# Local attention and DeltaNet inputs staggered by steps, four-tile norms formed jointly, last branch's gates beside the state chain

### Which function is being tuned?

```python
h = rmsnorm(x, mix_norm_g)
(gla_q, ..., att_q, att_k, att_v, gdn_q, gdn_k, gdn_v, gdn_z, gdn_a, gdn_b, merge) = split(h @ w_in)
o_gla = gla_mixer(...)                       # gated linear attention
o_att = chunk_band_attention(att_q, att_k, att_v, att_rel_bias)   # 8 heads of 64, softmax with a bias
# gated DeltaNet, 4 heads of 128, chunks of 64:
qkv = silu(causal_conv4(concat([gdn_q, gdn_k, gdn_v])))
q, k = l2norm(q) * 128 ** -0.5, l2norm(k)    # t * rsqrt(sum(t * t) + 1e-6), per head
#   u, w by a triangular solve; then for each of 8 chunks, one after the other:
#   v_new = u - w @ state;  o = (q * exp(g)) @ state + attn_qk @ v_new
#   state = state * exp(g_last) + (k * decay).T @ v_new
o_gdn = o * rsqrt(mean(o * o) + 1e-6) * norm_g * silu(gdn_z)      # per head
y = sum over branches b of sigmoid(merge_b) * (o_b @ w_branch_b)
x = x + y @ w_out                            # then a feed-forward layer
```

### What was edited?

The attention's steps are staggered: the scores of a step are formed three steps ahead, the values of a step one step later, and its score, transpose and output banks are apart. The 16 DeltaNet input tiles have their product, copy, convolution, Silu and square in successive turns, and are advanced 1.7 filler steps per attention step, with three filler steps per tile. The l2 norms of four tiles are formed jointly: each tile's sum goes to 32 rows of one bank, one square root and one reciprocal serve four tiles, and a matmul against a column of the identity spreads each row back to 128 partitions. The four head norms of the DeltaNet output are formed in the same way. The gate products of branch 2 move from behind the head norms into the filler of the state chain, at two filler steps per chain step.

```diff
-RINGS = {"lin": (0, 1, 2, 3), "mat": (4, 5, 6, 7), "rot": (5, 6, 7), "out": (4,)}
+RINGS = {"lin": (0, 1, 2, 3), "mat": (4, 5, 6, 7), "att": (5, 6), "turn": (7,), "out": (4,)}
...
-        fill = self.pe_gdn_inputs(e, U, um, range(16))
-        pump(self.pe_attention(e), fill, 1.05)
+        fill = self.pe_gdn_inputs(e, U, um)
+        pump(self.pe_attention(e), fill, 1.7)
         drain(fill)
         self.pe_meet(e, "met2")
         fill = self.pe_merge(e, U, um, [(0, 40), (1, 28)])
         pump(self.pe_gdn(e), fill, 1.0)
+        fill = itertools.chain(fill, self.pe_last_gates(e, U, um))
+        pump(self.pe_gdn_states(e), fill, 2.0)
         drain(fill)
+        self.pe_gdn_norms(e)
         self.pe_meet(e, "met3")
-        drain(self.pe_merge(e, U, um, [(2, 52)]))
+        for f in range(KD):
+            drain(self.pe_product(e, "lin", ("mb", 2, f), "w_branch_gdn_2", f, lambda k: t(52 + k),
+                                  lambda k: self.branch_ready(2), range(4)))
...
-        def l2_norm(k):
-            bank = self.pe_take(e, "lin", "l2", k)
-            e.wait_ge(*self.AC.at("l2sq", k))
-            e.matmul(bank, self.c("one"), sq, start=True, stop=True).then_inc(PE.sem, PE.mark("l2", k))
-        for k in tiles:
-            yield from self.pe_product(e, "lin", ("gd", k), "w_in_2", 28 + k, U, um)
-            if 1 <= k <= 7:
-                l2_norm(k - 1)
-            yield
...
+        for k in range(16 + 3):
+            if k < 16:
+                yield from self.pe_product(e, "lin", ("gd", k), "w_in_2", 28 + k, U, um)
+            yield
+            if k in (7, 11):
+                g = (k - 7) // 4
+                bank = self.pe_take(e, "lin", "l2_sums", g)
+                for j in range(4):
+                    e.wait_ge(*AC.at("l2sq", 4 * g + j))
+                    last = e.matmul(bank[32 * j:32 * j + 32, :], self.c("one")[:, 0:32], SQ[4 * g + j], start=True,
+                                    stop=True)
+                last.then_inc(PE.sem, PE.mark("l2_sums", g))
+            if 10 <= k < 18:
+                j = k - 10
+                bank = self.pe_take(e, "lin", "l2", j)
+                e.wait_ge(*VE.at("l2_inverse", j // 4))
+                row = 32 * (j % 4)
+                e.matmul(bank, self.c("ident")[:, row:row + 1].to_broadcast([P, P]), STD[j // 4], start=True,
+                         stop=True).then_inc(PE.sem, PE.mark("l2", j))
+            yield
...
+    def pe_last_gates(self, e, U, um):
+
+        for f in range(KD):
+            yield from self.pe_product(e, "lin", ("mg", 2, f), "w_in_2", 60 + f, U, um)
+            yield
...  # pe_attention
         softmax(0)
         softmax(1)
         for n, (h, it) in enumerate(steps):
-            if n + 2 < len(steps):
-                softmax(n + 2)
-            rows, sc, i = slice(h % 2 * ATT_HD, (h % 2 + 1) * ATT_HD), SC[n % 3], n % 2
-            bank = self.pe_take(e, "rot", "att_t", n)
+            if n == 0:
+                softmax(2)
+            if n + 3 < len(steps):
+                softmax(n + 3)
+            bank = self.pe_take(e, "turn", "att_t", n)
             e.wait_ge(*VE.at("att_p", n))
             for j in range(it + 1):
-                last = e.transpose(pair(bank, j), pair(sc, j), self.c("ident"))
+                last = e.transpose(pair(bank, j), pair(SC[n % 3], j), self.c("ident"))
             last.then_inc(PE.sem, PE.mark("att_t", n))
+            if n:
+                values(n - 1)
             yield
-            (the value matmuls of step n, behind the yield)
+        values(len(steps) - 1)
...
+    def pe_gdn_norms(self, e):
+
+        PE, AC, VE, SQ = self.PE, self.AC, self.VE, self.gdn_norm_squares()
+        bank = self.pe_take(e, "mat", "gdn_sums")
+        for h in range(HEADS):
+            e.wait_ge(*AC.at("gdn_square", h))
+            last = e.matmul(bank[32 * h:32 * h + 32, :], self.c("mean_head")[:, 0:32], SQ[h], start=True, stop=True)
+        last.then_inc(PE.sem, PE.mark("gdn_sums"))
         for h in range(HEADS):
             bank = self.pe_take(e, "mat", "gdn_norm", h)
-            e.wait_ge(*AC.at("gdn_square", h))
-            e.matmul(bank, self.c("mean_head"), S[h % 2], start=True, stop=True).then_inc(PE.sem, PE.mark("gdn_norm", h))
-            yield
+            e.wait_ge(*VE.at("gdn_inverse"))
+            e.matmul(bank, self.c("ident")[:, 32 * h:32 * h + 1].to_broadcast([P, P]), self.S[2], start=True,
+                     stop=True).then_inc(PE.sem, PE.mark("gdn_norm", h))
...  # act_gdn_inputs
-        def l2_norm(k):
-            if k:
-                e.wait_ge(*PE.at("l2", k - 1))
-            AC.after(e).activation(SQ, Dt(k), ACT.Square).then_inc(AC.sem, AC.mark("l2sq", k))
-            e.wait_ge(*PE.at("l2", k))
-            e.wait_ge(*(VE.at("gd_conv", k + 1) if k < 7 else VE.at("l2", 6)))
-            self.act_std(e, STD, ("l2", k), 1e-6)
...
+            i = k - 1
+            if 0 <= i < 12:
+                e.wait_ge(*PE.at("gd", i))
+                if i >= 2:
+                    e.wait_ge(*VE.at("gd_conv", i - 2))
+                AC.after(e).activation(RAW[i % 2], self.bank("gd", i), ACT.Copy).then_inc(
+                    AC.sem, AC.mark("gd_raw", i, frees=("gd", i)))
...
+            i = k - 3
+            if 0 <= i < 12:
+                e.wait_ge(*VE.at("gd_conv", i))
+                AC.after(e).activation(Dt(i), Dt(i), ACT.Silu).then_inc(AC.sem, AC.mark("gd", i))
+            if 0 <= i < 8:
+                AC.after(e).activation(SQ[i], Dt(i), ACT.Square).then_inc(AC.sem, AC.mark("l2sq", i))
+            if k in (8, 12):
+                g = (k - 8) // 4
+                e.wait_ge(*PE.at("l2_sums", g))
+                self.act_std(e, STD[g], ("l2_sums", g), 1e-6)
...  # dve_attention
-        softmax(0)
-        softmax(1)
+        scaled(0)
+        scaled(1)
+        shares(0)
         for n in range(len(steps)):
             if n + 2 < len(steps):
-                softmax(n + 2)
+                scaled(n + 2)
+            if n + 1 < len(steps):
+                shares(n + 1)
             yield
```

More of the change, by code:

```diff
@@ L747, in softmax, with values @@
                      stop=True).then_inc(PE.sem, PE.mark("att_s", n))
-        softmax(0)
-        softmax(1)
-        for n, (h, it) in enumerate(steps):
-            if n + 2 < len(steps):
-                softmax(n + 2)
-            rows, sc, i = slice(h % 2 * ATT_HD, (h % 2 + 1) * ATT_HD), SC[n % 3], n % 2
-            bank = self.pe_take(e, "rot", "att_t", n)
-            e.wait_ge(*VE.at("att_p", n))
-            for j in range(it + 1):
-                last = e.transpose(pair(bank, j), pair(sc, j), self.c("ident"))
-            last.then_inc(PE.sem, PE.mark("att_t", n))
-            yield
+        def values(n):
+            h, it = steps[n]
+            rows = slice(h % 2 * ATT_HD, (h % 2 + 1) * ATT_HD)
             if h % 2 == 0 and it == 0:
@@ L765, in pe_attention @@
                 e.wait_ge(*AC.at("av", j))
-                last = e.matmul(pair(obank[rows], it), V(j)[:, h * ATT_HD:(h + 1) * ATT_HD], pair(PT[i], j),
+                last = e.matmul(pair(obank[rows], it), V(j)[:, h * ATT_HD:(h + 1) * ATT_HD], pair(PT[n % 2], j),
                                 start=j == 0, stop=j == it)
             last.then_inc(PE.sem, PE.mark("att_v", n))
+        softmax(0)
+        softmax(1)
+        for n, (h, it) in enumerate(steps):
+            if n == 0:
[3 more added lines that the diff above has]
+            bank = self.pe_take(e, "turn", "att_t", n)
+            e.wait_ge(*VE.at("att_p", n))
+            for j in range(it + 1):
+                last = e.transpose(pair(bank, j), pair(SC[n % 3], j), self.c("ident"))
+            last.then_inc(PE.sem, PE.mark("att_t", n))
+            if n:
+                values(n - 1)
+            yield
+        values(len(steps) - 1)
     def pe_gdn(self, e):
@@ L825, in pe_gdn, with pe_gdn_states @@
             yield from in_step(head(h, *sets[0]), head(h + 1, *sets[1]))
+    def pe_gdn_states(self, e):
+        t, PE, AC, VE = self.t, self.PE, self.AC, self.VE
+        Dt = lambda k: t(self.GD[k])
+        WT, ATN, KDT = (lambda h, o=o: t(o + h) for o in (44, 48, 63))
+        UV = t(59, 4)
         st = lambda c: t(52 + c % 4)
@@ L1293, in act_block2 @@
         self.act_meet(e, "met1")
-        fill = self.act_gdn_inputs(e, range(16), [S[0], S[1], S[2]])
-        pump(self.act_attention(e), fill, 1.05)
+        fill = self.act_gdn_inputs(e)
+        pump(self.act_attention(e), fill, 1.7)
         drain(fill)
@@ L1299, in act_block2 @@
         pump(self.act_gdn(e), fill, 1.0)
+        fill = itertools.chain(fill, self.act_last_gates(e))
+        pump(self.act_gdn_states(e), fill, 2.0)
         drain(fill)
+        self.act_gdn_norms(e)
+        self.act_highs(e, "mb", 2, 0)
         self.act_meet(e, "met3")
[L1302 to L1308, removed]
+        for f in range(KD):
+            self.act_highs(e, "mb", 2, f)
+            e.wait_ge(*VE.at("y2", f))
```

(140 more changed lines are left out.)

38 lines of the change are left out of this document (20 added, 18 removed).

### Where does the old version spend its time?

How to read it: one execution, slowest core, us unless ns; L and a number is a source line. 1 busy time by engine, 2 the same in 40 slices (tenths; PEclk the granted TensorE clock), 3 DMA queues, 4 the chain that set the end, 5 groups by cost and what they waited for, 6 DMA issues and landing times.

```text
span 4158.8 us, 40064 instructions
## 1 busy us (share of the span) xinstructions
PE 3667.8 (88%) x15604; PEld 2830.2 (68%) x15604; DVE 2130.0 (51%) x2801; ACT 1468.0 (35%) x1824; POOL 291.0 (7%) x152
## 2 busy tenths in 40 slices
PE   7999778898999866778997999998998888798998
PEld 5887665576887555545775678874786666686886
DVE  7556699644333356454333243334537776534443
ACT  2322226423222553345221232233425445323222
POOL 3000000000000233111220100000000000000000
PEclk9999899899999977778998999999999999898999
DMA  7553112122322110111111222321221111122222
GB/s 289 187 183 111 61 65 77 64 85 72 99 99 92 51 41 31 38 35 40 44 46 38 77 81 96 97 91 57 69 89 52 50 51 51 51 95 68 98 99 72
DMA packets 94110, 331.52 MB, mean 80 GB/s; under 512 B 10448, under 2 KB 11600, under 8 KB 93664
## 3 DMA queue, kind: packets, MB, share of 16 engines
q1 hardware_dynamic: 92336, 325.68, 23.7%
q10 hardware_dynamic: 1584, 3.28, 0.2%
HBM read 326.82 MB, written 2.10 MB: 79 GB/s over the span
## 4 chain that ended last, share of the span: by engine, by line
PE 65%; DVE 23%; ACT 9%; issue 2%; DMA 0%; DVEq 0%; POOL 0%; SPq 0%; ACTq 0%; POOLq 0%
PE bank L371 16%; PE bank L372 16%; PE bank L373 16%; DVE work L1893 7%; PE bank L416 3%; DVE scratch L1797 2%; DVE weight_ring_low L1699 2%; PE bank L440 2%; PE bank L441 2%; PE bank L442 2%; PE bank L375 2%; PE bank L786 2%; DVE work L2478 1%; ACT weight_ring_high L1048 1%; ACT L1645 1%
## 5 line engine op out<-in xcount | busy, mean ns | idle before, releaser
L371 PE MATMUL bank<-work_split,weight_ring_high 128*128 128x512 f32 x3664 | 1510.9, 412 | 113.8 <-DVE weight_ring_low L1699 93.1
L372 PE MATMUL bank<-work_split,weight_ring_high 128*128 128x512 f32 x3664 | 1457.7, 398 | 0.0
L373 PE MATMUL bank<-work_split,weight_ring_low 128*128 128x512 f32 x3664 | 1454.4, 397 | 0.0
L371 PEld LDWEIGHTS bank<-work_split,weight_ring_high 128*128 128x128 f32 x3664 | 708.3, 193 | 331.2 <-issue 99.1
L1699 DVE TENSOR_TENSOR weight_ring_low<-weight_ring,weight_ring_high 128x1024 fp32r<-128x1024 f32 (+1 forms) x452 | 547.6, 1211 | 558.6 <-ACT weight_ring_high L1048 545.5
L372 PEld LDWEIGHTS bank<-work_split,weight_ring_high 128*128 128x128 f32 x3664 | 708.5, 193 | 154.5 <-issue 15.4
L373 PEld LDWEIGHTS bank<-work_split,weight_ring_low 128*128 128x128 f32 x3664 | 706.1, 193 | 152.8
L1048 ACT ACTIVATE weight_ring_high<-weight_ring 128x1024 fp32r<-128x1024 f32 (+1 forms) x528 | 554.7, 1051 | 686.0 <-PE bank L373 475.0
L1699 POOL TENSOR_TENSOR weight_ring_low<-weight_ring,weight_ring_high 128x1024 fp32r<-128x1024 f32 x76 | 187.5, 2467 | 1018.5 <-ACT weight_ring_high L1048 622.4
L440 PE MATMUL bank<-work_split,weight_ring_high 128*128 128x512 f32 x448 | 181.4, 405 | 64.4 <-DVE work_split L1786 44.9
L1893 DVE SCALAR_TENSOR_TENSOR work<-work,vector_columns 128x511 f32<-128x511 f32 (+14 forms) x240 | 176.7, 736 | 8.5
(11 more groups left out here) (335 smaller groups left out, 3319.1 us busy)
## 6 DMA issues: line engine op xcount, KB each, us to landing
weight_ring<-weights SPq DMA_DIRECT2D x504, 512.0 KB, 3.3
work<-ada_w_T SPq DMA_DIRECT2D x72, 512.0 KB, 4.4
weight_ring<-weights SPq DMA_DIRECT2D x24, 384.0 KB, 3.0
weight_ring<-weights SPq DMA_DIRECT2D x24, 256.0 KB, 2.6
work<-x SPq DMA_DIRECT2D x4, 512.0 KB, 11.5
work<-rel_rows ACTq DMA_DIRECT2D x8, 256.0 KB, 2.8
out<-work SPq DMA_DIRECT2D x1, 2048.0 KB, 6.2
constant_columns<-constants SPq DMA_DIRECT2D x1, 1408.0 KB, 7.6
```

Source lines behind the costliest of these rows:

```text
L371: e.matmul(bank, pair(w[0], at), x, start=first, stop=False)
L372: e.matmul(bank, pair(w[0], at), x_low, start=False, stop=False)
L373: last = e.matmul(bank, pair(w[1], at), x, start=False, stop=end)
```

### How fast was the old version?

| | |
|---|---|
| three runs, median | 4159.26 us |
| profiled execution | 4160.61 us, span in the trace 4158.8 us |
| PE busy | 3667.8 us, 88% of the span |
| DVE, ACT, POOL busy | 2130.0, 1468.0, 291.0 us |
| mean granted TensorE clock | 0.933 |
| chain that ended last | PE 65%, DVE 23%, ACT 9%, issue 2% |
| RECIPROCAL of a 128x512 tile on DVE (L1797) | 31 of them, 3352 ns each |
| table load on ACT (L1467, L1344, L1077) | 1283 ns each |

### Did it help?

| | before | after |
|---|---|---|
| median | 4159.35 us (4158.56 to 4162.14, 4 runs) | 4048.40 us (4045.47 to 4050.57, 4 runs) |
| profiled execution / span | 4160.61 / 4158.8 us | 4050.57 / 4048.8 us |
| mean granted TensorE clock | 0.933 | 0.947 |
| PE, DVE, ACT busy | 3667.8, 2130.0, 1468.0 us | 3635.1, 2113.8, 1450.6 us |

A forecast was written before the change was run, and what follows sets the result against it. The prediction took PE's own work, nearly continuous once its stops for ACT go, to bound the attention. Savings of 83 (attention), 13 (head norms) and 4 us (gates) sum to 100, so 4059 us, between 4038 and 4094.

The forecast's parts named there:

- What would be left: Attention: only PE's work stays, 167 us at full clock, clock about 0.95, some 8 us of waits: about 182 us, 83 less.
- Why it had been long: Attention, 265 us: PE stops for ACT, 38.7 us before norm sums, 18.4 before value matmuls; the lowered clock lengthens matmuls behind.
- Which of the two parts: Attention: both stops go, 38.7 us by norm sums several tiles after squares, 18.4 by values a step after their copy.
- Head norms: DeltaNet output norms: four rounds of 8.4 us become one joint round at half clock, 33 to about 20 us, 13 less.
- Gates beside the state chain: State chain: moved gates save no PE work but fill the 4 us that PE idles there, 4 us less.
- Slower by a low clock held through the attention: Attention: one short stop per step keeps 1.2 GHz, 167 us of work become 334, about 4211 us; slower given 0.03.

### Why was the prediction right, and where its reasons were not?

The forecast was 4059 us, within 4038 to 4094; the kernel took 4048.4 us.

**The main cause.** In the kernel before, each of the eight normed DeltaNet input tiles passed through ScalarE, VectorE, ScalarE, TensorE, ScalarE and VectorE one after the other, 11.8 us of links, and the next attention step and the next product stood behind them on in-order engines, 7.2 us more; together they make the pace, a tile every 19.0 to 20.6 us (10 for the last). Up to the last norm sum the stretch took 165 us, and 94 for the eight tiles behind it. The change gives each link its own turn, so that no engine waits for the one just issued, and the stretch becomes TensorE's work: 172.6 us for 16 tiles in place of 260.0. With all that lies behind the attention put back as before, the kernel took 4070.5 us in place of 4159.2, so this part is worth 88.7 of the 111 us.

**What would be left.** It was forecast that TensorE's own work would set the attention stretch: 167 us at full clock, a clock of 0.95, and 8 us of waits. The bound was right: TensorE was busy 165.5 of 172.6 us, at a clock of 0.92 and then 1.00, and idle for 7. The three terms add up to 184 us, where the prediction wrote 182. Its 265 us also held 5 us of the next stretch, so it is the saving that compares: 83 us forecast, 87.4 measured. The work was counted too high. The eight spreads took 8.8 us, about as forecast, but the joint sums took 2.1 us where the eight single ones had taken 16.6 at half clock, 8.3 at full; that saving of 6 us was left out.

**Where the 11 us went by which the forecast was high.** Between the traces: attention 4.4 us, head norms 3.6, gates 2.6, and the DeltaNet heads 1.9, for which nothing was forecast; 2.5 us were lost behind the last merge, and no run shows why.

**Why it had been long.** The prediction read the stretch as TensorE's stops (38.7 us at the sums, 18.4 at the values) plus matmuls lengthened by the low clock behind each stop. This step failed. With each stop at a sum filled by 20 matmuls that nobody needs, the clock was 0.84 and 0.89 in place of 0.75 and 0.81, and the kernel took 4160.9 us, as before: TensorE was busy 15 us less with its own work and waited 34.6 us at the values in place of 18.4. With the eight 3.35 us reciprocals on VectorE left out, for which TensorE never waited by name, the kernel took 19.3 us less, while the stops at the sums stayed at 38.0 us. In TensorE's rows that gain looks like 7 us less waiting and 14 us less busy time at a higher clock (0.85 in place of 0.79), though not one of its instructions had been touched. So most of the idle time and the low clock were marks of a loop through three engines, not the price of it. What the prediction had described, TensorE's order with its stop, is a second and shorter loop: it showed at 16.6 to 17.3 us a tile once the reciprocals were out. The number held because after the change TensorE does bound the stretch, and for that side the sum was built on its work alone; it did not need the reason why the stretch had been long.

The Trainium skill, Perfetto Trace Analysis, section Matmul Optimizations, says that matmuls should run back to back because power follows utilization; in the run with the stops filled the clock did rise, and the time did not fall. The same page, section Optimization Strategies, says to speed up the engines that hold the critical path when TensorE waits for them, and the run without reciprocals agrees.

**What stays open.** The filled stops left the matmuls of the next product as slow as they were, and some of those lie in the loop, where the low clock cost at most some 4 us, an estimate from the rounds of 20.0 to 20.6 us against those of 19.0. In the 94 us behind the last norm sum TensorE was busy 82.7 at a clock of 0.87; what the clock cost there was not tested.

**Which of the two parts.** The prediction had each part take away its own stop. They are not independent: the new inputs alone gave 49.3 us, the staggered attention alone 13.2, both 88.7. With the new inputs alone, the waits at the values grew from 18.4 to 25.3 us; with the staggered attention alone, 35.6 of the 38.7 us at the sums stayed. Forming the norms of four tiles jointly was counted only as 8 us more work; it is also worth 14.5 us, since with eight separate roots and reciprocals, in turns of their own, VectorE was busy 86 of 109 us and TensorE waited 14.3 us for it, in place of 2.7.

**Head norms.** Forecast 13 us less, from 33 to 20; 34.5 became 17.9 us, 16.6 less. The chain is as described: 5.2 us to the root, 4.1 for root and reciprocal, 8.6 for the spreads with the gating under them. The mean clock was 0.72 where half was assumed.

**Gates beside the state chain.** Forecast 4 us, from 4 us of idle. The chain grew by 39.0 us and the last merge with the output product shrank by 45.6: 6.6 us. Over both, TensorE's idle time fell from 7.2 to 4.5 us, and its busy time from 152.7 to 148.8, though the work was about the same (busy time times clock, 145 and 146 us): the mean clock was higher, 1.00 in place of 0.97 in the chain and 0.93 in both merges. Why it was higher in the chain was not tested.

**Slower by a low clock held through the attention.** No sign of it: from 1800 us on TensorE waited at most 1.4 us at a time, and the clock stood at 1.00.

### What carries over to other kernels?

Idle time and a low clock on the busiest engine say that it is held up, not by what. Look at the pitch at which a stop repeats and lay out all links of one round on all engines; if the sum of the links, with what stands behind them, makes the pitch, shortening any link pays, down to the next loop (here 2.5 us shorter), and making the waiting engine faster outside the loop pays nothing. When work is interleaved on in-order engines, each hand-over to another engine wants a turn of its own in the text, in both of the interleaved parts at once, since here one part done alone left or lengthened the wait in the other. A long operation that works on equal rows (root and reciprocal of a norm) can serve several tiles at once, and this counts even when its engine is not full on average.

### What did the runs show of the hardware that was not expected?

VectorE and GpSimd hold each other up. After the change three of the twelve convolutions fall on GpSimd's splitting of weights (L1767), which none did before. Three of the timeline's rows, with and without the overlap:

```profile
1749.98 4.34 DVE L1961 SCALAR_TENSOR_TENSOR work<-scratch,vector_columns,work 128x511 f32<-128x511 f32 x3
1751.00 2.78 POOL L1767 TENSOR_TENSOR weight_ring_low<-weight_ring,weight_ring_high 128x1024 fp32r<-128x1024 f32 x1 [7.18 <-ACT weight_ring_high L1100]
...
1809.89 2.32 DVE L1961 SCALAR_TENSOR_TENSOR work<-scratch,vector_columns,work 128x511 f32<-128x511 f32 x3
```

Three taps take 4.34 us with the overlap and 2.32 without, and GpSimd's instruction 2.78 in place of 2.38. A scaling of 128x384 that began inside another such instruction took four times its 0.42 us:

```profile
1818.87 2.42 POOL L1767 TENSOR_TENSOR weight_ring_low<-weight_ring,weight_ring_high 128x1024 fp32r<-128x1024 f32 x1 [9.63 <-ACT weight_ring_high L1100]
...
1819.83 1.68 DVE L2323 TENSOR_SCALAR work<-work,small 128x384 f32<-128x384 f32 x1
```

It ended 0.2 us behind GpSimd's. The Trainium skill, SBUF — State Buffer, section Who interferes with whom, says that the two engines share a pair of ports and that a VectorE instruction with two inputs in SBUF contends with one of GpSimd that reads SBUF; the convolution's rows agree with it. For VectorE's two-port modes, which it says a scaling of this kind can enter, it has the engine that issues first hold the pair for the whole instruction; the scaling's row agrees with it.

A change of ScalarE's function costs 1.28 us and no more here: a square ends at 1812.61, the load runs from 1812.63 for 1.28 us, and the root starts at 1813.92. The Trainium skill, ScalarE: Activation LUTs, section What ACT_TABLE_LOAD costs, gives the same 1283 ns for the load, and another 1380 ns of draining for each switch, which this place does not show; the measurement decides for this place.

Eight joint sums do not take the time of eight single ones. The four sums of a group, each with 32 columns of ones, ran in 1.06 us together, where a single sum on 128 columns took 1.12 us in the run with the stops filled and 2.08 before:

```profile
1803.04 1.06 PE L627 MATMUL bank<-work,constant_columns 128*32 128x512 f32 x8
```
